# Six weight slabs at the end of the attention loop, as rounded part and remainder

**Profiler page.** How to read it: one execution, slowest core, us unless ns; L and a number is a source line. 1 busy time by engine, 2 the same in 40 slices (tenths; PEclk the granted TensorE clock), 3 DMA queues, 4 the chain that set the end, 5 groups by cost and what they waited for, 6 DMA issues and landing times.

```text
span 1519.7 us, 23979 instructions
## 1 busy us (share of the span) xinstructions
PE 1482.0 (98%) x9775; PEld 1317.3 (87%) x9775; DVE 741.1 (49%) x1407; ACT 682.6 (45%) x1006; POOL 862.4 (57%) x364
## 2 busy tenths in 40 slices
PE   7999999999999999999999999999999999899998
PEld 7977778889899897777888889989999989799997
DVE  5978865421211697886542221129993454321112
ACT  5644222554444564422255444454445645643444
POOL 5710000878888671000086888878885536688886
PEclk9999999999999999999999999999999999999999
DMA  6633333556565562334365667656664433455654
GB/s 196 172 96 83 98 102 120 195 159 190 182 189 184 157 173 87 88 94 110 113 206 162 190 203 236 190 153 184 182 189 121 134 109 108 143 180 184 190 182 139
DMA packets 321554, 234.46 MB, mean 154 GB/s; under 512 B 9446, under 2 KB 304901, under 8 KB 321444
## 3 DMA queue, kind: packets, MB, share of 16 engines
q1 hardware_dynamic: 321444, 232.93, 50.7%
HBM read 231.82 MB, written 1.09 MB: 153 GB/s over the span
## 4 chain that ended last, share of the span: by engine, by line
PE 86%; ACT 4%; issue 3%; POOL 3%; DVE 2%; DMA 1%; SPq 0%; DVEq 0%; POOLq 0%; ACTq 0%
PE ps L667 20%; PE ps L1939 14%; PE ps L1053 7%; PE ps L1054 7%; PE ps L1055 7%; PE ps L1922 6%; PE ps L1923 6%; PE ps L1924 6%; POOL w_lo L1279 3%; DMA raw<-in_w_in_dram 1%; PE ps L1128 1%; PE ps L1165 1%; PE ps L2059 1%; PE ps L2073 1%; PE ps L2040 1%
## 5 line engine op out<-in xcount | busy, mean ns | idle before, releaser
L1279 POOL TENSOR_TENSOR w_lo<-raw,w_hi 128x1024 fp32r<-128x1024 f32 (+1 forms) x206 | 490.4, 2394 | 501.6 <-ACT w_hi L1313 500.8
L735 POOL TENSOR_TENSOR w_lo<-raw,w_hi 128x1024 fp32r<-128x1024 f32 x154 | 371.8, 2421 | 145.0 <-ACT w_hi L757 143.5
L1313 ACT ACTIVATE w_hi<-raw 128x1024 fp32r<-128x1024 f32 (+1 forms) x206 | 217.4, 1058 | 230.0 <-PE ps L667 96.0
L1053 PE MATMUL ps<-h_hi,w_hi 128*128 128x256 f32 x864 | 247.0, 286 | 1.3 <-DVE h_lo L918 1.2
L1054 PE MATMUL ps<-h_lo,w_hi 128*128 128x256 f32 x864 | 245.0, 284 | 0.0
L1055 PE MATMUL ps<-h_hi,w_lo 128*128 128x256 f32 x864 | 244.9, 283 | 0.0
L1922 PE MATMUL ps<-h_hi,w_hi 128*128 128x256 f32 (+1 forms) x816 | 232.5, 285 | 3.5 <-DVE h_lo L1559 2.0
L1923 PE MATMUL ps<-h_lo,w_hi 128*128 128x256 f32 (+1 forms) x816 | 230.6, 283 | 0.0
L1924 PE MATMUL ps<-h_hi,w_lo 128*128 128x256 f32 (+1 forms) x816 | 230.5, 283 | 0.0
L757 ACT ACTIVATE w_hi<-raw 128x1024 fp32r<-128x1024 f32 x154 | 161.9, 1058 | 141.4 <-PE ps L1055 76.4
L1939 PE MATMUL ps<-hN,raw 128*128 128x256 f32 x768 | 174.9, 383 | 0.0
(11 more groups left out here) (321 smaller groups left out, 2364.8 us busy)
## 6 DMA issues: line engine op xcount, KB each, us to landing
raw<-in_w_in_dram SPq DMA_DIRECT2D x160, 512.0 KB, 3.7
raw<-in_w_ff_dram SPq DMA_DIRECT2D x128, 512.0 KB, 4.0
raw<-in_w_ffn_in_dram SPq DMA_DIRECT2D x44, 512.0 KB, 3.7
raw<-in_w_ffn_out_dram SPq DMA_DIRECT2D x22, 512.0 KB, 3.3
raw<-in_w_out_dram SPq DMA_DIRECT2D x16, 512.0 KB, 3.2
raw<-in_w_br_gla_dram SPq DMA_DIRECT2D x8, 512.0 KB, 3.4
raw<-in_w_br_mla_dram SPq DMA_DIRECT2D x8, 512.0 KB, 3.5
raw<-in_w_br_s_dram SPq DMA_DIRECT2D x8, 512.0 KB, 3.8
```

Of the source, the lines that this page charges most:

```text
L735: nc.gpsimd.tensor_tensor(out=w_lo[(NS * L + i) % RING][:, 0:kt * n], in0=raw[(NS * L + i) % RING][:, 0:kt * n], in1=w_hi[(NS * L + i) % R ...
L1053: MM(out, w[0], x[0], start=first_k, stop=False, skip_group_check=skip)
L1279: nc.gpsimd.tensor_tensor(out=w_lo[(NS * l + i) % RING][:, 0:kt * n], in0=raw[(NS * l + i) % RING][:, 0:kt * n], in1=w_hi[(NS * l + i) % R ...
L1313: A_(w_hi[(NS * l + i) % RING][:, 0:kt * n], raw[(NS * l + i) % RING][:, 0:kt * n], ACT.Copy)\
```

**Starting point.**

| what | value |
|---|---|
| time, median of 3 runs (lowest to highest) | 1520.81 us (1519.29 to 1521.54) |
| profiled execution: its own time, and its span | 1521.44 us, 1519.7 us |
| TensorE (PE) busy | 1482.0 us, 98% of the span |
| VectorE (DVE) busy | 741.1 us, 49% |
| ScalarE (ACT) busy | 682.6 us, 45% |
| GpSimd (POOL) busy | 862.4 us, 57% |
| share of the chain that ended last | PE 86%, ACT 4%, issue 3%, POOL 3%, DVE 2% |
| granted TensorE clock, mean | 0.996 of full speed |

**Task.**

```python
for l in range(2):
    h = rms_norm(x, norm1_g[l])
    (cq, ckv, kpe, gq, gk, gv, glr, gr, su, gates) = split_in(h @ w_in[l])
    o_a = mla_mixer(cq, ckv, kpe, ...)            # 8 heads, causal attention
    o_b = gla_mixer(gq, gk, gv, glr, gr, ...)
    o_c = s5_mixer(su, ...)
    g = jax.nn.sigmoid(gates + gate_b[l]).reshape(B, L, 3, D)
    merged = (g[:, :, 0] * (o_a @ w_br_mla[l])
              + g[:, :, 1] * (o_b @ w_br_gla[l])  # four slabs, I_BRB
              + g[:, :, 2] * (o_c @ w_br_s5[l]))
    x = x + merged @ w_out[l]
    h2 = rms_norm(x, norm2_g[l])
    x = x + jnp.square(jax.nn.relu(h2 @ w_ff1[l])) @ w_ff2[l]
# the end of s5_mixer; y is the scan's output
    y = jax.nn.gelu(y)
    y = y * jax.nn.sigmoid(y @ w_glu + b_glu)     # two slabs, I_GLU
```

**Change tried.** The four I_BRB and two I_GLU slabs of each layer are no longer multiplied in fp32. In the attention loop ScalarE rounds each slab (`loop_hi`) and VectorE makes its remainder (`loop_lo`), into six tiles `wb_hi` and `wb_lo` of their own; TensorE then makes three fp32r products. The other operands, `rr` and the GELU's output, are split likewise, into `r_hi`, `r_lo`, `u_hi`, `u_lo`. A slot of `raw` is handed back when the remainder is made rather than when TensorE has used the slab. The square in GELU goes from VectorE to ScalarE (`ACT.Square`), one VectorE operation on `sq` falls away, and GELU's steps come earlier in the instruction order of both engines. Cut to its core:

```diff
...
     AHEAD = 5
+    I_LS, N_LS = I_BRB, I_BRA - I_BRB
     HALF_IN = {0: 5, 2: 6, 4: 7}
...
         y_lo = sb("y_lo", [P, 4, T], f32r, c=branch_in)
+        u_hi = sb("u_hi", [P, 4, T], f32r, c=branch_in)
+        u_lo = sb("u_lo", [P, 4, T], f32r, c=branch_in)
         branch_in.close()
         AR = sb("AR", [P, 8192], c=first)
-        WK = sb("WK", [P, 4608], c=first)
+        split_in = ExitStack()
+        wb_hi = [sb(f"wb_hi{i}", [P, SLAB], f32r, c=split_in) for i in range(3)]
+        wb_lo = [sb(f"wb_lo{i}", [P, SLAB], f32r, c=split_in) for i in range(3)]
+        split_in.close()
+        WK = sb("WK", [P, 6144], c=first)
         o_hi = sb("o_hi", [P, 4, T], f32r, c=branch_in)
...
         rr = MD[:, 7168:8192].rearrange("p (a t) -> p a t", a=4)
+        r_hi, r_lo = (w_lo[i][:, :].rearrange("p (a t) -> p a t", a=4) for i in (1, 0))
         kpe_g, kpe_r = fr[:, 0, 0, :], fr[:, 0, 1, :]
...
             return cols[p0:p1, at:at + 1]
+
+        def in_loop(i):
+            return I_LS <= i < I_LS + N_LS
+
+        def slab_parts(l, i):
+
+            if not in_loop(i):
+                return slab_w(l, i, w_hi), slab_w(l, i, w_lo)
+            return [part[(i - I_LS) % 3][:, :].rearrange("p (k n) -> p k n", k=4) for part in (wb_hi, wb_lo)]
...
                         sp.wait_ge(lo_done.s, lo_done(l, SPN[j + 1]))
+                    elif in_loop(j):
+                        sp.wait_ge(wl_ok.s, wl_ok(l, j - I_LS + 1))
                     else:
...
+                def loop_hi(k):
+
+                    i = I_LS + k
+                    act.wait_ge(load_sem(l, i), load_count(l, i))
+                    if k >= 3:
+                        act.wait_ge(used.s, used(l, i - 2))
+                    A_(wb_hi[k % 3][:, :], raw[(NS * l + i) % RING][:, :], ACT.Copy).then_inc(wh_ok.s, 1)
+
                 def take_pair(pr):
...
                         take_pair(n // 2 - 1)
-                    if n == 7:
-                        act.wait_ge(ge_in.s, ge_in(l, 1))
-                        A_(sq[:, 4:8, :], sq[:, 4:8, :], ACT.Tanh, scale=float(np.sqrt(2.0 / np.pi)))\
-                            .then_inc(ge_th.s, 1)
                     act.wait_ge(pt_ps.s, pt_ps(l, n + 1))
...
                         act.wait_ge(qk_ok.s, qk_ok(l, 1))
+                    if n == 5:
+                        loop_hi(0)
+                    if n == 6:
+                        loop_hi(2)
+                        act.wait_ge(ge_in.s, ge_in(l, 1))
+                        A_(sq[:, 4:8, :], sq[:, 4:8, :], ACT.Tanh, scale=float(np.sqrt(2.0 / np.pi)))\
+                            .then_inc(ge_th.s, 1)
                     if n < 6:
...
                         exps(n + 1)
+                    if n == 4:
+                        act.wait_ge(y_ps.s, y_ps(l, 7))
+                        A_(r_hi, rr, ACT.Copy).then_inc(rh_ok.s, 1)
+                    if n == 5:
+                        loop_hi(1)
+                        act.wait_ge(y_rd.s, y_rd(l, 4))
+                        A_(sq[:, 4:8, :], sq[:, 0:4, :], ACT.Square, scale=float(np.sqrt(0.044715))).then_inc(ge_sq.s, 1)
+                    if n == 6:
+                        loop_hi(3)
+                act.wait_ge(of_ok.s, of_ok(l, 3))
+                A_(u_hi[:, :, :], sq[:, 0:4, :], ACT.Copy).then_inc(uh_ok.s, 1)
                 take_pair(3)
+                loop_hi(4)
+                loop_hi(5)
                 for u in range(2):
...
+                def loop_lo(k):
+
+                    i = I_LS + k
+                    dve.wait_ge(wh_ok.s, wh_ok(l, k + 1))
+                    tt(wb_lo[k % 3][:, :], raw[(NS * l + i) % RING][:, :], wb_hi[k % 3][:, :], ALU.subtract)\
+                        .then_inc(wl_ok.s, 1)
+
                 y_, g_ = sq[:, 0:4, :], sq[:, 4:8, :]
...
                         rotate(h)
-                    if n == 6:
-                        link(V.tensor_scalar(g_, g_, 0.044715, 1.0, ALU.mult, ALU.add))
-                        tt(g_, g_, y_, ALU.mult).then_inc(ge_in.s, 1)
+                    if n == 7:
+                        dve.wait_ge(ge_th.s, ge_th(l, 1))
+                        stt(y_, g_, 1.0, y_, ALU.add, ALU.mult).then_inc(of_ok.s, 1)
                     normalise(n)
...
                     if n == 5:
+                        dve.wait_ge(rh_ok.s, rh_ok(l, 1))
+                        tt(r_lo, rr, r_hi, ALU.subtract).then_inc(rl_ok.s, 1)
                         y_take(dve, l, 3, stt)
-                        dve.wait_ge(y_rd.s, y_rd(l, 4))
-                        mul(g_, y_, y_)
+                        loop_lo(0)
+                    if n == 6:
+                        loop_lo(1)
+                        dve.wait_ge(ge_sq.s, ge_sq(l, 1))
+                        stt(g_, g_, 1.0, y_, ALU.add, ALU.mult).then_inc(ge_in.s, 1)
+                        loop_lo(2)
                     if n == 7:
-                        dve.wait_ge(ge_th.s, ge_th(l, 1))
-                        stt(y_, g_, 1.0, y_, ALU.add, ALU.mult).then_inc(of_ok.s, 1)
-
+                        loop_lo(3)
+                dve.wait_ge(uh_ok.s, uh_ok(l, 1))
+                tt(u_lo[:, :, :], y_, u_hi[:, :, :], ALU.subtract).then_inc(ul_ok.s, 1)
                 pair_lo(3)
+                loop_lo(4)
+                loop_lo(5)
                 gA, gB, gC = (G[:, KD * k:KD * k + KD, :] for k in range(3))
...
             def weights(l, i):
+                if in_loop(i):
+                    pe.wait_ge(wl_ok.s, wl_ok(l, i - I_LS + 1))
+                    return slab_parts(l, i)
                 if not is_split(SLABS[i]):
...
-                wh, wl = slab_w(l, i, w_hi), slab_w(l, i, w_lo)
+                wh, wl = slab_parts(l, i)
                 kt = SLABS[i][2]
...
                     last.then_inc(used.s, 1)
-                def branch_slab(first_slab, s, x):
+                def branch_slab(first_slab, s, x_hi, x_lo):
                     i = first_slab + s
...
                     for m in range(2):
-                        last = product32(l, i, pair(4 + s)[:, m, :], P * m, P, x)
+                        last = product(l, i, pair(4 + s)[:, m, :], P * m, P, x_hi, x_lo)
                     last.then_inc(used.s, 1)
...
                         pe.wait_ge(bu_rd.s, bu_rd(l, 8))
-                        branch_slab(I_BRB, 0, rr)
+                        pe.wait_ge(rl_ok.s, rl_ok(l, 1))
+                        branch_slab(I_BRB, 0, r_hi, r_lo)
                     else:
                         pe.wait_ge(p_ex.s, p_ex(l, 8))
-                        branch_slab(I_BRB, 2, rr)
+                        branch_slab(I_BRB, 2, r_hi, r_lo)
                     pe.wait_ge(p_ok.s, p_ok(l, n + 1))
...
                     elif n == 6:
-                        branch_slab(I_BRB, 1, rr)
+                        branch_slab(I_BRB, 1, r_hi, r_lo)
                     pe.wait_ge(pt_ok.s, pt_ok(l, n + 1))
...
-                branch_slab(I_BRB, 3, rr)
-                pe.wait_ge(of_ok.s, of_ok(l, 3))
+                branch_slab(I_BRB, 3, r_hi, r_lo)
+                pe.wait_ge(ul_ok.s, ul_ok(l, 1))
                 for s in range(2):
...
                     for m in range(2):
-                        last = product32(l, i, pair((U_GLU + s) % PGF)[:, m, :], P * m, P, sq)
+                        last = product(l, i, pair((U_GLU + s) % PGF)[:, m, :], P * m, P, u_hi, u_lo)
                     last.then_inc(used.s, 1)
```

More of the change, by code:

```diff
@@ L468, in build @@
         y_rd = sig("y_rd", 4)
+        wh_ok = sig("wh_ok", N_LS)
+        wl_ok = sig("wl_ok", N_LS)
+        rh_ok = sig("rh_ok", 1)
+        rl_ok = sig("rl_ok", 1)
+        uh_ok = sig("uh_ok", 1)
+        ul_ok = sig("ul_ok", 1)
+        ge_sq = sig("ge_sq", 1)
         ge_in = sig("ge_in", 1)
@@ L2320, in _ @@
             pe_second(pe)
-STEPS_ACT, STEPS_DVE = 5, 211
+STEPS_ACT, STEPS_DVE = 5, 209
 TWO_PI = (6.28125, 0.0019350051879882812, 3.019915981956753e-07)
```

**Effect.** The edit hardly moved the run time (-0.35%).

The kernel now takes 1514.68 us (median; 1514.38 to 1516.94) against 1520.79 us before, a ratio of 0.9965 with a 95% interval of 0.9956 to 0.9973. The medians differ by 6.1 us, but five of the nine times lie between 1514.38 and 1514.68 us, four between 1516.18 and 1516.94, and the median falls into the lower group; the ratio stands for 5.3 us, by its interval 4.1 to 6.7 us, and the means (1520.67 and 1515.42 us) differ by 5.3 us too. What sets the two groups apart is not known. The profiled execution took 1514.68 us, with a span of 1512.9 us.

The account below looks back on a forecast made before the run. TensorE was taken to bound the kernel where the change acts. Cheaper slabs 5.1 plus earlier loads 1.0 less new waits 3.3 gave 2.8 us a layer, 5.6 in two: 1515.2 us, range 1510.5 to 1518.8 with 8 chances in 10.

Parts of the forecast that it names:

- What the slabs save: On TensorE, each of six slabs falls from 3.65 us to 2.80 us, saving 5.1 us a layer.
- What the new waits cost: TensorE waits some 1.2 us at slab 1, 1.5 at slab 2, 0.6 at the first GLU slab: 3.3 a layer.
- the mechanism that was forecast: Queued copies, square, remainders and GELU steps on ScalarE and VectorE delay slab 1's remainder and the last exponentials; TensorE waits.
- What the earlier loads save: MLA slabs load earlier as VectorE hands raw slots back; 1.0 of TensorE's 1.2 us of waits goes.
- The sum: Per layer 5.1 + 1.0 - 3.3 = 2.8 us saved, 5.6 us in two layers: 1515.2 us.
- The way to a slower time: Softmax of blocks 6 and 7 held up twice, waits 8 us a layer, about 1524.6 us; slower given 0.08.
- The other rival: Experiments' theory that GELU's new place on ScalarE and VectorE is the gain: about 1515 to 1517 us alone; no chance given.

**Why the prediction came out near the time.**

The main cause of the gain (6.1 us between the medians, 5.3 us by the ratio and by the traces) is that TensorE, which bounds the kernel at the end of the attention loop and in the branches behind it, spends about 0.6 us less on each of six slabs a layer (3.56 us in fp32 against 2.95 us in three fp32r products for the first one), and that the raw slots are handed back early enough for the next branch's weights: in the first layer their loads begin at 255.90 us and not at 262.63, and TensorE waits 0.2 us for them and not 1.2. Neither does much alone. With the work of splitting kept, cheaper products with the slots held until used took 1519.18 us, fp32 products with the early hand-back 1519.74 us, and fp32 products with held slots 1521.77 us, against 1520.8 us before and 1514.68 us with both.

The predicted time, 1515.2 us, lies 0.5 us above the median. The mechanism was the one that acted, but two terms of its sum were too large and one too small, and they nearly cancel: 2.8 us a layer predicted, 2.67 measured in the trace, from the value product before the first changed slab to the first addition to the residual. That is in part luck. In part it is one error seen twice, as a slab that takes longer than thought lets TensorE arrive later at the wait behind it.

*What the slabs save: 5.1 us a layer predicted, 3.6 measured.* This is the term that was furthest off. It took 3.65 us for a slab in fp32 and 2.80 us in fp32r. The 3.65 us is a piece of the chain that ended last, which ends with the modelled tail of the last matmul; from start to start the same slab takes 3.56 us. The 2.80 us was taken from the middle of the MLA branch; the first of the six takes 2.95 us, as its matmuls start 0.12 us apart, and the second starts 0.22 us behind the first. So a slab saves about 0.6 us (0.52 to 0.63) and not 0.85.

*What the new waits cost: 3.3 us a layer predicted, 2.2 measured* from start to start (the profile's list of waits, which counts from modelled ends, shows 1.8 of it). The places were right: 0.83 us for the remainder of slab 1 (1.2 predicted), 1.20 us for the exponentials of block 7 (1.5 predicted), and 0.18 us at the first GLU slab (0.6 predicted). The queue was priced with each instruction's full duration, 1.06 us on ScalarE and 1.22 us on VectorE. In a queue whose inputs are ready the next one starts earlier, as the timeline of both engines after the change shows:

```profile
245.19 1.07 ACT L1522 ACTIVATE wb_hi<-raw 128x1024 fp32r<-128x1024 f32 x1
...
246.14 1.07 ACT L1556 ACTIVATE sq<-sq 128x1024 f32<-128x1024 f32 x1
...
247.08 0.40 ACT L1526 ACTIVATE o_hi<-ps 128x256 fp32r<-128x256 f32 x1
...
247.51 0.42 DVE L1606 TENSOR_TENSOR o_lo<-ps,o_hi 128x256 fp32r<-128x256 f32 x1 [1.48 <-ACT o_hi L1526]
...
247.85 1.22 DVE L1606 TENSOR_TENSOR wb_lo<-raw,wb_hi 128x1024 fp32r<-128x1024 f32 x1
...
248.98 1.22 DVE L1609 SCALAR_TENSOR_TENSOR sq<-sq 128x1024 f32<-128x1024 f32 x1
...
250.12 1.22 DVE L1606 TENSOR_TENSOR wb_lo<-raw,wb_hi 128x1024 fp32r<-128x1024 f32 x1
...
251.71 0.69 DVE L1864 TENSOR_REDUCE st<-ps 128x2 f32<-128x512 f32 x1
...
252.64 0.47 ACT L1511 ACTIVATE MD<-ps,st 128x256 f32<-128x256 f32 x1 [1.35 <-DVE st L1865]
```

Copy, square and pair's copy follow each other at 0.95 and 0.94 us, and VectorE's three operations at 1.13 and 1.14 us. The rows also show the mechanism that was forecast: the pair's copy stands behind the square, slab 1's remainder (247.85) behind the pair's remainder, and the maxima of block 7 (251.71) behind a GELU step and slab 2's remainder. With the square, GELU's steps and the remainder of slab 2 moved behind these, both longer waits vanished, each layer's stretch took 2.0 us less than with the change, and the kernel 1511.53 us.

*What the earlier loads save: 1.0 us a layer predicted, 1.3 measured* from the last GLU slab to the first addition to the residual (the listed waits for GpSimd's remainders fell from 1.2 to 0.2 us). As a difference from before this is near, but it understates what the early hand-back does: with that undone alone the kernel took 4.5 us more by the medians, 3.3 by the means. TensorE, now faster, then waited for these remainders 1.1 us in the first layer, about as long as the old one did (1.2 us), and 2.7 us in the second, against 1.1.

*The sum.* With the measured terms a layer saves 3.6 + 1.3 - 2.2 = 2.7 us, which is what its stretch shows. Two layers give 5.3 us, as the ratio of the times does. The remaining 0.8 us between the medians needs no cause in the kernel: the nine times after fall into two groups at least 1.5 us apart, and the parts of the program whose TensorE instructions don't change scatter by 4 us over the profiled executions.

*The way to a slower time,* both blocks' softmax held up until the waits reach 8 us a layer, did not happen; the waits stayed at 2.2 us. The kernel with the split's work, held slots and fp32 products took 1521.77 us, an interval of 0.9997 to 1.0016 of before: what the added work costs there is 1.0 to 1.6 us a layer by the traces. The other rival, that GELU's new place brings the gain, falls too: alone it measured 1520.45 us, a ratio of 1.0001 (0.9992 to 1.001).

**What to carry to other kernels.**

Price an operation on a saturated engine from start to start in the place where it will run, a queue of instructions by the distance of their starts, and a wait by the start that is late. Here the durations in a queue were too long by about a tenth, and the listed waits too short by 0.07 to 0.18 us each. When the bound engine gets faster, ask at once what feeds it next: the hand-back was worth 2 to 3 us beside the slow products and 3 to 5 us beside the fast ones. Where new work goes on engines with room, place it behind the instruction that the bound engine waits for next: the order alone decided on 2.0 us of waits a layer. And where a kernel's times fall into groups, set the means and one stretch of the trace beside the medians.

**What was not expected of the hardware.**

Three fp32r products in place of an fp32 product saved 17%: a slab went from 3.56 us to 2.95 us, a ratio of 1.21. The Trainium skill, on its page "FP8 and Floating Point Precision", section "TensorE Precision Notes", says that true FP32 takes four passes through the array; an estimate from that page's count, 4/3 of three single passes, would be 1.33, if each fp32r product were one pass. The traces stay below that estimate, and the measurement decides. From start to start an fp32 matmul took 3.56 / 8 = 0.445 us and an fp32r matmul 2.95 / 24 = 0.123 us: 3.6 of these fit into one of those, and not four.

The same fp32r shape did not run at the same pace everywhere: the 48 matmuls of the GLU slabs took 267.48 - 261.66 = 5.82 us, 0.121 us each, and 24 of the MLA branch 2.80 us before the change, 0.117 us each. What slows the former was not tried.
